# Merge transposes in the bank of the heads, side work in other slots, and units in the order B, C, A in tiles 1 to 3

### What is the reference?

```python
oa = window_sink_attention(...)    # A: 8 heads, keys within 128 tokens, a sink logit per head
ob = dense_block_attention(...)    # B: 4 heads, all 512 keys
oc = neighbourhood_attention(...)  # C: 4 heads, a 2-D neighbourhood with a learned bias
merged = concat([rmsnorm(oa, g[:512]), rmsnorm(ob, g[512:768]), rmsnorm(oc, g[768:])])
x = x + gt1 * dot(merged, w_out)
hn = rmsnorm(x, g_ffn) * (1 + sc2) + sh2
x = x + gt2 * expert_choice_ffn(hn, ...)    # 16 experts, each takes 64 tokens of a sequence
```

### What was edited?

In tiles 1 to 3 the units come in the order B, C, A (`unit_at`), and half 0 of such a tile is B and C, half 1 is A. Tile 0 keeps A, B, C. `merged` transposes into bank 5 or 6, the bank from which the heads of its half were just read, with semaphores of its own; PV of the next tile into that bank waits for `merged_read` instead of `heads_read`. `norm`, `normed`, `turn_1` and both router parts move by one or two slots, and the sink step follows the A units.

```diff
+def group(i, half):
+    return half if i == 0 else 1 - half
+
+def unit_at(k):
+    i, r = divmod(k, 16)
+    return 8 * group(i, r // 8) + r % 8
...
-AFTER = [(8, "sink"), (11, "lift_a"), (12, "back_a"), (13, "heads_a"), (14, "scale_a"), (17, "merged_0"), (18, "split_0"),
-         (19, "lift_b"), (20, "back_b"), (21, "heads_b"), (22, "scale_b"), (24, "merged_1"), (25, "split_1")]
+AFTER = [(8, "sink_0"), (11, "lift_0"), (12, "back_0"), (13, "heads_0"), (14, "scale_0"), (16, "sink_1"), (17, "merged_0"), (18, "split_0"),
+         (19, "lift_1"), (20, "back_1"), (21, "heads_1"), (22, "scale_1"), (24, "merged_1"), (25, "split_1")]
 AFTER += [(25 + 4 * half + quarter, f"out_{half}{quarter}") for half in range(2) for quarter in range(4)]
-AFTER += [(33, "norm"), (34, "normed"), (34, "turn_0"), (35, "turn_1"), (36, "router_0"), (37, "router_1")]
+AFTER += [(34, "norm"), (34, "turn_0"), (35, "normed"), (36, "turn_1"), (38, "router_0"), (39, "router_1")]
...
-NEXT = [(66, "next_norm_0"), (68, "next_turn_0"), ...
+NEXT = [(67, "next_norm_0"), (68, "next_turn_0"), ...
...
-SIDE_ITEMS = ("merged_0", "merged_1", "out_03", "out_13", "turn_0", "turn_1", "router_1")
+SIDE_ITEMS = ("out_03", "out_13", "turn_0", "turn_1", "router_1")
...
@@ TensorE, PV @@
                             if m % 8 == 1 and m >= 16:
-                                pe.wait_ge(heads_read, 8 * it + m // 8 - 1)
+                                pe.wait_ge(merged_read, 8 * it + m // 8 - 1)
...
@@ TensorE, merge @@
                     if kind in ("merged_0", "merged_1"):
                         half = int(kind[-1])
-                        side_turn(i)
                         pe.wait_ge(merged, 8 * it + 2 * i + 1 + half)
                         for a in range(4):
-                            o = 512 * half + P * a
-                            ins = pe.transpose(bank[7][:, a * P:(a + 1) * P], og[:, o:o + P], ident)
-                        ins.then_inc(side_full, 1)
-                        side += 1
+                            o = 512 * group(i, half) + P * a
+                            ins = pe.transpose(bank[5 + half][:, a * P:(a + 1) * P], og[:, o:o + P], ident)
+                        ins.then_inc(merged_turned, 1)
...
@@ TensorE, output projection: the half that is ready first comes first @@
-                        for kk in range(2 * quarter, 2 * quarter + 2):
+                        for n in range(2 * quarter, 2 * quarter + 2):
+                            kk = 4 * group(i, n // 4) + n % 4
...
@@ VectorE, merge @@
-                        dve.wait_ge(side_full, len(SIDE) * it + SIDE[kind, i])
+                        at = 4 * group(i, half)
+                        dve.wait_ge(merged_turned, 8 * it + 2 * i + half + 1)
                         if i:
                             dve.wait_ge(side_full, len(SIDE) * it + SIDE["out_13", i - 1])
-                        dve.tensor_tensor(hT[0][:, 4 * half:4 * half + 4, :], bank[7][:, :].rearrange("p (a b) -> p a b", a=4),
-                                          bc(rows_t[:, R_GGRP + 4 * half:R_GGRP + 4 * half + 4], P), ALU.mult)\
-                            .then_inc(side_free, 1)
+                        dve.tensor_tensor(hT[0][:, at:at + 4, :], bank[5 + half][:, :].rearrange("p (a b) -> p a b", a=4),
+                                          bc(rows_t[:, R_GGRP + at:R_GGRP + at + 4], P), ALU.mult)\
+                            .then_inc(merged_read, 1)
```

More of the change, by code:

```diff
@@ L54, in keys @@
     return 0, TILES
-AFTER = [(8, "sink"), (11, "lift_a"), (12, "back_a"), (13, "heads_a"), (14, "scale_a"), (17, "merged_0"), (18, "split_0"),
-         (19, "lift_b"), (20, "back_b"), (21, "heads_b"), (22, "scale_b"), (24, "merged_1"), (25, "split_1")]
+AFTER = [(8, "sink_0"), (11, "lift_0"), (12, "back_0"), (13, "heads_0"), (14, "scale_0"), (16, "sink_1"), (17, "merged_0"), (18, "split_0"),
+         (19, "lift_1"), (20, "back_1"), (21, "heads_1"), (22, "scale_1"), (24, "merged_1"), (25, "split_1")]
 AFTER += [(25 + 4 * half + quarter, f"out_{half}{quarter}") for half in range(2) for quarter in range(4)]
-AFTER += [(33, "norm"), (34, "normed"), (34, "turn_0"), (35, "turn_1"), (36, "router_0"), (37, "router_1")]
+AFTER += [(34, "norm"), (34, "turn_0"), (35, "normed"), (36, "turn_1"), (38, "router_0"), (39, "router_1")]
 SLOTS = 16 * (TILES - 1) + AFTER[-1][0] + 1
-NEXT = [(66, "next_norm_0"), (68, "next_turn_0"), (70, "next_mod_0"), (74, "next_lo_0"), (75, "next_norm_1"), (77, "next_turn_1"),
+NEXT = [(67, "next_norm_0"), (68, "next_turn_0"), (70, "next_mod_0"), (74, "next_lo_0"), (75, "next_norm_1"), (77, "next_turn_1"),
         (81, "next_00"), (82, "next_01"), (83, "next_10"), (83, "next_mod_1"), (83, "next_hi_2"), (84, "next_hi_3"), (84, "next_lo_2"),
@@ L260, in trunk @@
         side_full, side_free = sem("side_full"), sem("side_free")
+        merged_turned, merged_read = sem("merged_turned"), sem("merged_read")
         out_hi, out_lo = sem("out_hi"), [sem("out_lo0"), sem("out_lo1")]
@@ L385, in attend @@
                 for kind, i, k in schedule(s):
-                    if kind in ("heads_a", "next_norm_0", "next_norm_1"):
+                    if kind in ("next_norm_0", "next_norm_1"):
                         powers(0, 1)
-                    if kind == "heads_b":
-                        powers(1, 2)
+                    if kind in ("heads_0", "heads_1"):
+                        powers(*((0, 1), (1, 2))[group(i, int(kind[-1]))])
                     if kind == "norm":
@@ L554, in attend @@
                         if k < UNITS:
-                            u = k % 16
+                            u = unit_at(k)
                             grp, st = unit(u)[0], u
@@ L565, in attend @@
                         if 0 <= m < UNITS and m % 2 == 0:
-                            n = keys(m // 16, m % 16)[1] * P
+                            n = keys(m // 16, unit_at(m))[1] * P
                             act.wait_ge(p_turned, UNITS * it + m + 1)
@@ L570, in attend @@
                             act.activation(pbuf[:, 3, 0:n], bank[3][:, 0:n], ACT.Copy).then_inc(pt_by_s, 1)
-                    if kind == "sink":
+                    if kind in ("sink_0", "sink_1") and group(i, int(kind[-1])) == 0:
                         act.wait_ge(sink_arg, TILES * it + i + 1)
@@ L575, in attend @@
                         spread_gate(6)
-                    if kind in ("lift_a", "lift_b"):
-                        half = "ab".index(kind[-1])
+                    if kind in ("lift_0", "lift_1"):
+                        half = int(kind[-1])
                         act.wait_ge(pv_done, UNITS // 2 * it + 8 * i + 4 * half + 4)
@@ L584, in attend @@
                         half = int(kind[-1])
-                        act.wait_ge(side_free, len(SIDE) * it + SIDE[kind, i])
+                        act.wait_ge(merged_read, 8 * it + 2 * i + half + 1)
                         if i:
                             act.wait_ge(side_full, len(SIDE) * it + SIDE["out_13", i - 1])
-                        part_h = slice(4 * half, 4 * half + 4)
+                        part_h = slice(4 * group(i, half), 4 * group(i, half) + 4)
                         act.activation(merged_hi[:, part_h, :], hT[0][:, part_h, :], ACT.Copy).then_inc(merged_hi_ready, 1)
@@ L879, in attend @@
                         dve.wait_ge(merged_hi_ready, 8 * it + 2 * i + half + 1)
-                        m = hT[0][:, 4 * half:4 * half + 4, :]
-                        dve.tensor_tensor(merged_lo[:, 4 * half:4 * half + 4, :], m, full(merged_hi[:, 4 * half:4 * half + 4, :]),
+                        part_h = slice(4 * group(i, half), 4 * group(i, half) + 4)
+                        dve.tensor_tensor(merged_lo[:, part_h, :], hT[0][:, part_h, :], full(merged_hi[:, part_h, :]),
                                           ALU.subtract)\
@@ L893, in attend @@
                         dve.tensor_copy(shift[:, :], bank[7][:, 0:EXPERTS]).then_inc(side_free, 1)
-                    if kind == "sink":
-                        dve.wait_ge(biased, UNITS * it + 16 * i + 8)
+                    if kind in ("sink_0", "sink_1") and group(i, int(kind[-1])) == 0:
+                        dve.wait_ge(biased, UNITS * it + 16 * i + 8 * int(kind[-1]) + 8)
                         dve.tensor_tensor(stat[:, 16:24], smin[:, i % 2, 0:8], sinks[:, :], ALU.add).then_inc(sink_arg, 1)
-                    if kind in ("heads_a", "heads_b"):
-                        a = kind == "heads_a"
-                        half = 0 if a else 1
+                    if kind in ("heads_0", "heads_1"):
+                        half = int(kind[-1])
+                        g = group(i, half)
@@ L901, in attend @@
                         dve.wait_ge(probs_ready, UNITS * it + 16 * i + 8 * half + 8)
-                        if a:
+                        if g == 0:
                             dve.wait_ge(sink_exp, TILES * it + i + 1)
```

(49 more changed lines are left out.)

### Where does the old version spend its time?

The page is one execution under the profiler, slowest core; times in us unless marked ns, Lnnn a source line. Parts: engine busy times, 40 slices in busy tenths (PEclk is TensorE's granted clock), DMA queues, the critical chain, the costliest instruction groups (busy, mean ns, idle before and its releaser), DMA issues.

```text
span 2572.6 us, 32676 instructions
## 1 busy us (share of the span) xinstructions
PE 2323.6 (90%) x11898; PEld 1702.1 (66%) x11898; DVE 1769.0 (69%) x2820; ACT 1492.3 (58%) x2653; POOL 503.5 (20%) x198
## 2 busy tenths in 40 slices
PE   5899889989589999999979989899984999999994
PEld 2556666656468888888736666565663888888883
DVE  1437645475479999999824575537546899999995
ACT  0326423354278888888613453325424888898884
POOL 0000000000013444433300000000000234443333
PEclk8899989999789999999979999899996999999997
DMA  9503112200469999999990300303005999999995
GB/s 402 231 1 132 50 56 88 110 38 18 164 263 384 384 397 383 394 384 387 373 414 28 131 26 34 135 1 132 17 34 226 363 385 390 390 393 387 381 379 194
DMA packets 54287, 583.91 MB, mean 227 GB/s; under 512 B 6095, under 2 KB 6095, under 8 KB 22865
## 3 DMA queue, kind: packets, MB, share of 16 engines
q1 hardware_dynamic: 36288, 514.87, 48.8%
q0 software_dynamic: 14384, 54.36, 7.1%
q10 hardware_dynamic: 3456, 12.58, 1.3%
HBM read 544.04 MB, written 39.85 MB: 227 GB/s over the span
## 4 chain that ended last, share of the span: by engine, by line
PE 80%; DVE 8%; DMA 7%; issue 3%; ACT 2%; POOL 1%; ACTq 0%; SPq 0%; POOLq 0%; DVEq 0%
PE bank L1406 9%; PE bank L1407 9%; PE bank L1408 9%; PE bank L1188 8%; PE bank L1419 5%; PE bank L1421 5%; PE bank L1420 5%; DMA ring<-in_w_ada 4%; PE bank L1263 3%; PE bank L1280 3%; PE bank L1293 3%; PE bank L1325 3%; PE bank L1326 2%; PE bank L1327 2%; PE bank L1184 2%
## 5 line engine op out<-in xcount | busy, mean ns | idle before, releaser
L1021 DVE TENSOR_TENSOR ring_r<-ring,w_hi 128x1024 fp32r<-128x1024 f32 x768 | 885.5, 1218 | 9.4 <-ACT w_hi L622 9.4
L622 ACT ACTIVATE w_hi<-ring 128x1024 fp32r<-128x1024 f32 x768 | 738.0, 1047 | 0.0
L1408 PE MATMUL bank<-w_hi,x_lo 128*128 128x512 f32 x1024 | 403.5, 394 | 0.0
L367 POOL TENSOR_TENSOR stat<-stat,neg_half 128x1 f32<-128x1 f32 (+2 forms) x88 | 67.6, 768 | 1037.6 <-DVE stat L924 509.9
L562 ACT ACTIVATE pbuf<-pbuf,smin 128x256 f32<-128x256 f32 (+2 forms) x192 | 117.5, 612 | 260.6 <-DVE smin L844 256.6
L420 POOL DMA_INDIRECT residual<-nat,idx_t x16 | 156.3, 9770 | 401.6 <-DVE nat L1052 401.6
L1188 PE MATMUL bank<-ring,hT 128*128 128x512 f32 x512 | 226.7, 599 | 0.0
L1408 PEld LDWEIGHTS bank<-w_hi,x_lo 128*128 128x128 f32 x1024 | 193.2, 189 | 45.1
L1406 PE MATMUL bank<-w_hi,merged_hi 128*128 128x512 f32 x512 | 204.4, 399 | 12.4 <-DVE x_lo L1030 12.4
L1419 PE MATMUL bank<-w_hi,hid_hi 128*128 128x512 f32 x512 | 207.9, 406 | 0.0
L420 POOL DMA_INDIRECT residual<-xn,idx_t x16 | 139.2, 8701 | 330.3 <-DVE xn L1052 290.1
(11 more groups left out here) (204 smaller groups left out, 4015.0 us busy)
## 6 DMA issues: line engine op xcount, KB each, us to landing
ring<-in_w_gate SPq DMA_DIRECT2D x64, 2048.0 KB, 10.2
ring<-in_w_up SPq DMA_DIRECT2D x64, 2048.0 KB, 9.8
ring<-in_w_down SPq DMA_DIRECT2D x64, 2048.0 KB, 9.8
ring<-in_w_ada SPq DMA_DIRECT2D x24, 2048.0 KB, 23.6
ring<-in_w_in SPq DMA_DIRECT2D x16, 2048.0 KB, 24.4
ring<-in_w_out SPq DMA_DIRECT2D x8, 2048.0 KB, 10.1
residual<-X POOLq DMA_DIRECT2D x16, 512.0 KB, 3.0
normed<-xn POOLq DMA_DIRECT2D x16, 512.0 KB, 3.1
```

The costliest lines, as they stand in the source:

```text
L622: act.activation(w_hi[at % HI][:, :, :], ring[j][:, kk:kk + 2, :], ACT.Copy).then_inc(hi_ready, 1)
L1021: dve.tensor_tensor(ring_r[j][:, kk:kk + 2, :], ring[j][:, kk:kk + 2, :], full(w_hi[at % HI][:, :, :]), ALU.subtract).then_inc(lo_ready, 1)
L1408: ins = pe.matmul(out, lo, high, start=False, stop=(k == KT - 1))
```

### What were the times without the change?

| | before |
|---|---|
| median of 3 runs | 2576.0 us (2574.56 to 2576.31) |
| the profiled execution's own time | 2574.36 us |
| its span | 2572.6 us |
| TensorE (PE) busy | 2323.6 us, 90% |
| VectorE (DVE) busy | 1769.0 us, 69% |
| ScalarE (ACT) busy | 1492.3 us, 58% |
| mean granted TensorE clock | 0.952 of full speed |
| chain that ended last | PE 80%, DVE 8%, DMA 7%, issue 3%, ACT 2% |

### Did it help?

New time over old: 0.9837, so faster.

| | before | after |
|---|---|---|
| median | 2575.89 us (4 runs, 2574.56 to 2576.31) | 2533.84 us (4 runs, 2527.89 to 2538.84) |
| span of the profiled execution | 2572.6 us | 2526.1 us |
| TensorE (PE) busy | 2323.6 us, 90% | 2305.8 us, 91% |
| DVE, ACT busy | 1769.0, 1492.3 us | 1767.3, 1492.0 us |

The ratio is 0.9837, 95% interval 0.9814 to 0.986: 42 us less. The profiled execution was the fastest of its four; in it the span fell by 46.5 us.

What follows compares the result with a forecast made beforehand. TensorE's waits were taken to bound attention: about 34 us at tile boundaries, three quarters of it gained, so 2576 - 26 = 2550 us, range 2535 to 2570; faster by over 0.2% had chance 0.80.

Steps and rivals of the forecast that it cites:

- PE sets the pace in attention, and its waits there are the gain: Attention: TensorE sets the pace wherever output-projection work fills its gaps; waits at stake elsewhere were put at 51.7 us.
- 26 us, from three boundaries a pass at 2.8 us, three quarters of it: Tile boundaries in four attention passes: about 2.8 us at each of three, 34 us; three quarters taken as gain, 26 us.
- the full stretch: First pass, 284 to 303 us: output projection said to be tile 0's among tile 1's units, TensorE busy 19.00 of 19.00 us.
- The last tile still ends in a serial chain, so nothing was counted behind the last score: End of each attention pass: the last tile's serial chain was expected to stay, so not all waits could go.
- Moving the projection next to the light A units fills the gaps: Attention tiles: projection quarters beside A units, turns and router over B and C, give most score pairs TensorE work.
- Merge and first projection quarter no longer wait for bank 7: 4.2 and 9.0 us: Merge transposes leave bank 7, so waits of 4.2 us before them and 9.0 us before the projection end.
- PV waiting for the merge to be read (the way to a slower kernel): First PV of each half tile: 24 waits of 0.92 us, other waits only moving, give 2598 us; slower had chance 0.08.

### Why was the prediction right on the sign and wrong on size and reason?

The main cause of the measured 42 us is where side work (turns, router, merge) stands in the engines' queues and which bank it holds, not the order of the units. With the new slots and the merge in its own bank but the old order A, B, C the kernel took 2531.0 us, and with all three parts 2533.8. The slots alone brought the kernel from 2575.9 to 2546.7 us (29), the bank alone from 2577.3 to 2556.6 (21); together they give 45, a little less than their sum. The largest part of the slots is the router's: moved by two slots alone it gave 21.9 us. Put back alone in the changed kernel it cost 27.5, but there it also shared a slot with the second turn.

- *PE sets the pace in attention, and its waits there are the gain.* Right in the main: busy times of the other engines did not change, and 45.8 of the 46.5 us by which the span fell lie in the attention passes and what follows them up to the next scores or the last router. Of these, 34.2 us are idle time of PE.
- *26 us, from three boundaries a pass at 2.8 us, three quarters of it.* For the stretches of scores that was near: they fell by 21.3 us. It was near by luck in part, since the order of the units, the first source named for it, had no share: with the old order put back they fell by 26.4. The rows were also read loosely: the projection in the full stretch is tile 1's among tile 2's units, and of the 3.15 us that PE stands idle from 266 to 284 us only 0.80 lies before score matmuls, 1.16 before the second turn. Neither changes the sum.
- *The last tile still ends in a serial chain, so nothing was counted behind the last score.* This is the step that failed: it put the time behind the last scores at nothing, and that part fell by 24.5 us. The chain is serial still, but before it held turns, router and router read of the tile before, which the last heads do not need: PE's last merge transposes of the four passes waited 14.2 us for the heads, and 1.9 in the changed kernel. Those pieces stood there because VectorE and TensorE take their queues in order. With only VectorE's read of the router result moved behind the heads the kernel took 2563.4 us against 2577.3. Of the time behind the last scores the new slots alone took 11.0 us, the bank alone 13.6, both with the old order 18.4; of the other 6.1 the new order moves 5.1 to before the last score. PE's own waits show only that it waited for the heads, not what stood ahead of the heads in VectorE's queue. Among the scores the queues of both engines count: in the second pass of layer 0 the router moved alone cut that stretch from 147.1 to 144.6 us, and its read moved alone to 146.1.
- *Moving the projection next to the light A units fills the gaps.* Wrong. With the order A, B, C put back, PE stood idle 8.6 to 9.2 us among the scores of a pass, and 8.5 with B, C, A (13.7 before). So most of the idle time went while the A units kept their place. The new order moves about 5 us of work over the four passes from behind the last score to before it.
- *Merge and first projection quarter no longer wait for bank 7: 4.2 and 9.0 us.* Both waits are gone, but they are not what the bank gave. With the bank alone PE waited 4.5 us more between the turns and 6.8 more at PV, and its idle time in attention and what follows it fell by 5.9 us net. The time fell by 20.7 us all the same, because PE's busy time fell by 15.7 in these stages for the same instructions. In the second pass of layer 0 the bank also let the first turn start 11.1 instead of 11.7 us after the last score, and the last projection 0.8 instead of 1.9 us after the start of the last merge transposes.
- *PV waiting for the merge to be read (the way to a slower kernel).* It did not come to that. Of the 24 products that could wait so, 16 did not wait and 8 waited 0.7 us each, and these began 3.6 us after the merge had been read; the same 8 waits stand in the kernel with the new slots and the old bank. What rose is PV's wait for probabilities, from 11.4 to 16.8 us. That comes with the bank: 18.2 us with the bank alone, 10.6 with the slots alone. The merge transposes no longer wait for VectorE's read of the projection, so the product behind them is reached sooner, but the copy that it needs still stands behind that read in VectorE's queue.

What stays open is why PE's busy time fell with the bank. A part of it is there at unchanged clock, among the scores of the third pass (133.4 to 131.7 us). With the bank alone the mean granted clock was 0.953 to 0.956 of full speed against 0.949 to 0.951; the difference of 0.0045 over 2555 us would be some 11 us by an estimate that takes PE as busy throughout. What kept the clock higher no run tells.

### What carries over to other kernels?

When side work is interleaved with a pipeline by a table of slots, check for each engine what stands ahead of the critical instruction in the same slot; an instruction that waits for a long side chain blocks everything listed behind it, and moving that one read by two slots was worth 14 us here. Shared accumulation banks work like a queue too, so give a step a bank that is free at that time anyway; it was worth 21 us here, of which the waits that went explain the smaller part. Sum a scheduling change over the drain of the pipeline as well as its steady part, and try the parts one at a time before crediting the most visible of them.

### What did the hardware show that was not expected?

The runs of the changed kernel differ by 0.4%, and the granted clock goes with them: mean 0.956, 0.954, 0.952 and 0.949 of full speed at 2527.89, 2531.74, 2535.93 and 2538.84 us.

In the tail the clock falls to the lower of its two levels, 1.2 GHz. Busy times in steps of 4 us, columns as above, clock third from the end; before:

```profile
648.00:652.00 4.00, 2.07 (x17) 1.40 (x14) 2.04 (x5) 2.31 (x4) 1.12 (x2) 1.00 0.53 213
652.00:656.00 4.00, 3.11 (x17) 3.00 (x16) 0.82 (x3) 0.00 (x0) 0.00 (x0) 0.53 0.09 32
656.00:660.00 4.00, 1.09 (x4) 0.72 (x4) 1.79 (x8) 0.00 (x0) 0.72 (x1) 0.50 0.00 0
660.00:664.00 4.00, 3.44 (x8) 2.77 (x9) 1.20 (x2) 0.63 (x1) 0.00 (x0) 0.50 0.00 0
664.00:668.00 4.00, 4.00 (x15) 3.11 (x15) 0.00 (x0) 0.00 (x0) 0.00 (x0) 0.77 0.00 0
```

and after:

```profile
630.00:634.00 4.00, 1.97 (x18) 1.52 (x19) 3.51 (x9) 1.96 (x5) 1.51 (x2) 1.00 0.34 133
634.00:638.00 4.00, 2.85 (x21) 2.51 (x20) 3.04 (x8) 0.56 (x1) 1.13 (x2) 0.77 0.33 135
638.00:642.00 4.00, 4.00 (x12) 3.32 (x12) 1.38 (x2) 0.63 (x1) 0.00 (x0) 0.50 0.00 0
642.00:646.00 4.00, 4.00 (x16) 3.14 (x16) 0.00 (x0) 0.00 (x0) 0.00 (x0) 0.88 0.00 0
```

In the last slice at full clock ahead of the fall PE was busy 2.07 and 1.97 of the 4 us. The projection then starts at the lower clock: its first matmuls take 0.63 us, later ones 0.39 to 0.40. A share x at the lower level gives a mean of 1 - x/2, so the low stretch is about 13.6 us long before and 6.8 after. Less time at the lower clock is thus a second part of the gain. That the shorter chain is its cause is not shown: behind the same pass, reckoned in the same way from the mean clock, the lower clock lasted about 12.7 us (0.85 of full speed over 42.2 us) when only the router was moved and the last merge transposes came 18.8 us after the last score, and about 7.2 us (0.91 over 39.8 us) when only the bank was changed and they came after 20.2 us. The Trainium skill, page "TensorE: Matmul & The Clock Gate", section "What's actually happening", names these two levels and says that how busy the engine has been sets the clock; the rows agree, with 1.00 and 0.50 of full speed and the fall behind the half-idle slices.
